# Attention in a two-block transformer kernel: an order of its own for each engine

## The chip, the cores and the metric

The kernel runs on one core of one Trainium2 chip. The metric is the device time of one execution in microseconds (us). The engines named here are PE (TensorE, the matrix multiplier), ACT (ScalarE), DVE (VectorE) and SP (SyncE, which here only issues DMAs). Each engine takes its instructions strictly in the order in which the program lists them, and waits on semaphores of the others.

## The reference

Two transformer blocks in float32 over 256 tokens of width 1024. The part that matters here is the attention of the second block: 16 query heads of 64, 4 key and value heads, a root-mean-square norm of each query and key head, a rotation (rope), softmax, and the output projection.

```python
qkv = h @ w_qkv
q, k, v = jnp.split(qkv, [1024, 1280], axis=-1)
q = rmsnorm(q.reshape(B, S, 16, 64), q_g)
k = rmsnorm(k.reshape(B, S, 4, 64), k_g)
q, k = axial_rope(q, rope), axial_rope(k, rope)
s = jnp.einsum('bqhgd,bkhd->bhgqk', qblk, k) * scale
p = jax.nn.softmax(s, axis=-1)
o = jnp.einsum('bhgqk,bkhd->bqhgd', p, v)
return o.reshape(B, S, 1024) @ w_o
```

Before it stand the first block (gating, two other attentions, a wide feed-forward part), behind it a dense part, a gated linear attention, another dense part, and a final norm.

## The kernel before

**Numbers in two parts.** Weights come from HBM in chunks of 1 MB (128 x 2048 float32, tile `raw`, four slots, loaded by SP). ACT rounds a chunk to `w_hi` (line 580) and DVE subtracts that from the chunk to get `w_lo` (line 1025); both tiles have three slots. Activations are treated alike: `h_hi` by ACT (line 600), `h_lo` by DVE. A product is then three passes on PE: high by high (line 1698), low by high (1699), high by low (1706). An output tile of a projection (128 features x 256 tokens) is 24 such matmuls.

**One list for all engines.** `schedule()` returns one list of steps. Each engine walks through the whole list and carries out the steps for which it has a function under that name, so the list fixes the order on every engine at once. A step such as `att_b` means three different pieces of work that depend on one another, and they stand at one place.

**Attention's steps.** Heads go in 8 pairs, t = 0 to 7.
- `qkv` n: PE projects chunk n (0 keys, 1 values, 2 to 5 queries); with a second number only one of its two tiles. On ACT and DVE the same step rounds weight chunks that come later.
- `q_a` t: ACT takes the query tile out of PSUM (829) and squares it (833). `q_b` c: PE forms head means of two tiles (2209), and DVE adds them up (1480) and rotates both tiles (`turn`, 1467 to 1473). `q_scale` c: ACT makes the factors (854, 856). `k_a`, `k_b`, `k_c`: the same for keys, `k_c` being their rotation.
- `att_a` t: PE computes the scores of the pair into two PSUM banks (2225), DVE takes their maxima (1513, 1518). `att_exps` t: ACT exponentials (865). `att_scale` t: DVE divides by the sums (1525, 1530).
- `att_b` t: PE transposes the weights (2235), ACT copies them out (875). `att_o` t: PE multiplies by the values (2246). `att_y` t: pairs 0 and 1 are copied out by DVE (1536) and rounded later by `split`; from pair 2 on ACT rounds straight from PSUM (600) and DVE forms the low part (1540).
- `heads_out` q, half: PE adds four feature tiles of the output projection into banks 4 to 7, from output weights `wo` q and head pairs 4*(q // 2) + 2*half and the next. On ACT and DVE the step rounds the next chunks of weights. `rescale` (DVE, 1086) and `add_down` (DVE, 1448, with 1067) finish the sum into `x_t`, whose parts feed the dense step `mlp_in` 0 0.

**Banks.** `take` hands out the eight PSUM banks in rotation, and PE waits there until the job that last had the bank has been read. `reserve` takes banks 4 and 5, then 6 and 7, out of the rotation for the output sums. A weight slot is free once PE has used the chunk three before it.

The matmul of one tile, for orientation:

```python
for k in range(KT):
    operand(idx, k)
    high_by_both(dst, wview(w_hi, slot, KT)[:, k, m * P:m * P + P], (h_hi[:, k, :], h_lo[:, k, :]), k == 0)
low_weights(key)
for k in range(KT):
    ins = crossed(dst, wview(w_lo, slot, KT)[:, k, m * P:m * P + P], h_hi[:, k, :], k == KT - 1)
```

Of the kernel before, what the change touches and what calls it, by code (L numbers as in the profile page):

```python
# [42 lines left out]
EARLY = 2  # L43
# [100 lines left out]
def schedule():  # L144
# [31 lines left out]
    for i in range(FF_STEPS + 1):  # L176
# [4 lines left out]
    s += [("qkv", 0), ("quarters", 2), ("qkv", 1, 0), ("sums",), ("qkv", 1, 1), ("k_a", 0), ("k_a", 1),  # L181
          ("qkv", 2, 0), ("r_cols", 3), ("k_b", 0), ("k_b", 1), ("q_a", 0), ("values",), ("qkv", 2, 1), ("q_a", 1),
          ("k_c",), ("q_b", 0), ("q_scale", 0), ("qkv", 3, 0), ("q_a", 2), ("att_a", 0), ("att_exps", 0),
          ("qkv", 3, 1), ("q_a", 3), ("att_a", 1), ("att_exps", 1), ("att_scale", 0), ("q_b", 1), ("q_scale", 1),
          ("qkv", 4, 0), ("att_b", 0), ("att_a", 2), ("att_exps", 2), ("q_a", 4), ("att_scale", 1), ("qkv", 4, 1), ("att_o", 0),
          ("att_y", 0), ("att_b", 1), ("q_a", 5), ("att_a", 3), ("att_exps", 3), ("att_scale", 2), ("q_b", 2), ("q_scale", 2),
          ("qkv", 5, 0), ("att_o", 1), ("att_y", 1), ("att_b", 2), ("q_a", 6), ("att_a", 4), ("att_exps", 4), ("att_scale", 3),
          ("qkv", 5, 1), ("q_a", 7), ("att_o", 2), ("att_b", 3), ("q_turn", 6), ("att_scale", 4), ("split", 4, 0), ("split", 4, 1), ("att_y", 2), ("reserve", 4), ("att_a", 5), ("att_exps", 5), ("q_b", 3), ("q_turn", 7),
          ("q_scale", 3), ("att_o", 3), ("att_b", 4), ("att_y", 3), ("att_a", 6), ("att_exps", 6), ("att_scale", 5),
          ("heads_out", 0, 0), ("rescale", 0), ("att_o", 4), ("att_b", 5), ("att_scale", 6), ("att_y", 4), ("reserve", 6),  # L190
          ("heads_out", 0, 1), ("rescale", 1), ("att_o", 5), ("att_y", 5), ("att_a", 7), ("att_b", 6), ("att_exps", 7),
          ("heads_out", 1, 0), ("att_scale", 7), ("rescale", 2), ("att_o", 6), ("att_b", 7), ("att_y", 6),
          ("heads_out", 1, 1), ("rescale", 3), ("att_o", 7), ("heads_out", 2, 0), ("att_y", 7), ("heads_out", 3, 0),
          ("heads_out", 2, 1), ("heads_out", 3, 1), ("add_down", "wo")]
# [42 lines left out]
def build(nc, a, out, known):  # L237
# [3 lines left out]
    with ctx:  # L241
# [321 lines left out]
        def _(act):  # L563
# [20 lines left out]
            def ahead(key):  # L584
                weights_upto(SPLIT_OF[key] + SPLIT_SLOTS - 1)
# [228 lines left out]
            def heads_out(q, half):  # L814
                if q < 3 and half == 0:
                    ahead(("wo", q))

            def qkv(n, m=0):
                if m == 0:
                    ahead(("qkv", n))  # L820
# [49 lines left out]
            def att_b(t):  # L870
# [8 lines left out]
            def att_y(t):  # L879
                if t >= EARLY:  # L880
                    act.wait_ge(*at("job", "att_o", t))
                    high(4, t, bank("att_o", t)[:, 0:S])
# [84 lines left out]
            def finish():  # L967

                act.wait_ge(*at("w_lo", len(SPLITS) - 1))
                for t in range(TT):  # L970
                    for half in range(2):
# [24 lines left out]
                     "project": project, "heads_out": heads_out, "ff_up": ff_up, "down": down, "qkv": qkv, "q_a": q_a,  # L996
                     "sums": sums, "k_a": k_a, "k_b": k_b, "values": values, "q_scale": q_scale, "att_exps": att_exps, "att_b": att_b,
                     "att_y": att_y, "mlp_up": mlp_up, "mlp_act": mlp_act, "gla": gla, "gla_in": gla_in, "gate": gate, "mix": mix,
# [7 lines left out]
        def _(dve):  # L1006
# [39 lines left out]
            def qkv(n, m=0):  # L1046
                if n == 0:
                    dve.wait_ge(*at("late_const_landed", 0))
                if m == (1 if n == 3 else 0):
                    ahead(("qkv", n))  # L1050

# [36 lines left out]

            def heads_out(q, half):
                if half == 0:  # L1090
                    ahead(("wo", q))
# [383 lines left out]
            def q_b(c):  # L1475
# [7 lines left out]
                if c < 3:  # L1483
                    q_turn(t, 2)

            def q_turn(t, n=1):
# [21 lines left out]
            def att_a(t):  # L1508
# [24 lines left out]
            def att_y(t):  # L1533
                if t < EARLY:
                    dve.wait_ge(*at("job", "att_o", t))
                    dve.tensor_copy(y_t[:, t, :], bank("att_o", t)[:, 0:S]).then_inc(*mark("dve_read", "att_o", t))
                    same(("full", 4, t), ("dve_read", "att_o", t))
                else:
# [103 lines left out]
            def finish():  # L1642

                dve.wait_ge(*at("g_last_landed", 0))
                for t in range(TT):
                    for half in range(2):
# [16 lines left out]
                     "unscaled": unscaled, "sums": sums, "r_cols": r_cols, "rescale": rescale, "heads_out": heads_out,  # L1663
                     "project": project, "ff_up": ff_up, "mlp_act": mlp_act, "add_down": add_down, "q_b": q_b, "q_turn": q_turn,
                     "k_a": k_a, "k_b": k_b, "k_c": k_c, "att_a": att_a, "att_scale": att_scale,
                     "att_y": att_y, "gla_in": gla_in, "gate": gate, "keys": keys, "mix": mix,
# [679 lines left out]
```

## Time and profile before

| | us |
|---|---|
| median of 3 runs | 927.99 |
| lowest, highest | 925.64, 2305.28 |
| the profiled execution's own time | 926.72 |
| its span in the trace | 924.9 |
| PE busy | 901.5 (97%) |
| DVE busy | 620.4 (67%) |
| ACT busy | 495.5 (54%) |

The profiled execution's own time is 1.8 us above its span. Attention lies at about 341 to 438 us of the span: the query, key and value projections begin at 341.3 and the dense part's first matmuls at 437.8. Busy times of PE overlap, since matmuls are pipelined; idle time and the distance from one start to the next say more.

### The profile page before, as it was taken

The page shows a single profiled execution, that of the slowest core. Times are in us where ns is not written, and L with a number is a line of the kernel's source. Part 1 is how long each engine was busy: PE and PEld are TensorE (multiplying, and loading weights), DVE is VectorE, ACT ScalarE, POOL GpSimd, SP SyncE. Part 2 cuts the span into 40 slices and gives each one's busy share as a digit, 9 for nine tenths or more (in the row PEclk, how much of TensorE's full clock was granted, in tenths as well). Part 3 has the DMA queues.
Part 4 walks back from the last instruction along what each step waited for, and adds up shares of the span by engine and source line. Part 5 has one row for each costly group of instructions (what it writes and reads, how often), then busy time and mean ns, then how long its engine had stood idle before and what let it go on. Part 6 is the DMA issues. An engine that isn't in the chain of part 4 may idle for free.

```text
span 924.9 us, 17480 instructions
## 1 busy us (share of the span) xinstructions
PE 901.5 (97%) x7233; PEld 839.5 (91%) x7233; DVE 620.4 (67%) x988; ACT 495.5 (54%) x736; POOL 0.2 (0%) x4
## 2 busy tenths in 40 slices
PE   6999999999999999989999999999999999999997
PEld 4888787999999998779999999999999998888886
DVE  3786666867767686887655555566886756666664
ACT  4449656755555576765634444446666654443333
POOL 0000000000000000000000000000000000000000
PEclk9999999999999999999999999999999999999999
DMA  9997869575555586424465555455443655555541
GB/s 326 362 328 240 292 227 367 163 265 177 171 200 183 202 164 137 92 81 148 163 222 187 183 184 182 143 182 183 137 140 121 196 182 181 183 183 182 182 137 46
DMA packets 133883, 176.34 MB, mean 191 GB/s; under 512 B 20864, under 2 KB 113452, under 8 KB 133804
## 3 DMA queue, kind: packets, MB, share of 16 engines
q1 hardware_dynamic: 132844, 173.05, 57.5%
q10 hardware_dynamic: 960, 2.16, 0.7%
q8 instruction: 58, 0.95, 0.4%
q14 instruction: 21, 0.17, 0.1%
HBM read 174.16 MB, written 1.05 MB: 189 GB/s over the span
## 4 chain that ended last, share of the span: by engine, by line
PE 77%; DVE 8%; ACT 6%; DMA 3%; issue 3%; SPq 2%; ACTq 0%; DVEq 0%
PE psum L1706 23%; PE psum L1698 20%; PE psum L1699 19%; PE psum L1702 4%; PE psum L1703 4%; DVE w_lo L1025 2%; DMA raw<-in_w_in_dram 2%; ACT w_hi L580 2%; DMA raw<-in_w_ada_dram 1%; PE psum L1799 1%; PE psum L2296 1%; PE psum L2225 1%; ACT arena L865 1%; DVE small L1513 1%; DVE h_lo L1067 1%
## 5 line engine op out<-in xcount | busy, mean ns | idle before, releaser
L1698 PE MATMUL psum<-h_hi,w_hi 128*128 128x256 f32 x1352 | 329.1, 283 | 1.6 <-DVE h_lo L1223 0.7
L580 ACT ACTIVATE w_hi<-raw 128x2048 fp32r<-128x2048 f32 x135 | 256.8, 1905 | 132.1 <-PE psum L1706 114.0
L1699 PE MATMUL psum<-h_lo,w_hi 128*128 128x256 f32 x1352 | 324.9, 279 | 0.0
L1025 DVE TENSOR_TENSOR w_lo<-raw,w_hi 128x2048 fp32r<-128x2048 f32 x135 | 304.1, 2278 | 20.9 <-ACT w_hi L580 20.9
L1698 PEld LDWEIGHTS psum<-h_hi,w_hi 128*128 128x128 f32 x1352 | 254.7, 188 | 9.8 <-issue 7.3
L1699 PEld LDWEIGHTS psum<-h_lo,w_hi 128*128 128x128 f32 x1352 | 254.6, 188 | 0.8
L1706 PE MATMUL psum<-h_hi,w_lo 128*128 128x256 f32 x1352 | 186.1, 280 | 1.0 <-DVE w_lo L1025 0.8
L1706 PEld LDWEIGHTS psum<-h_hi,w_lo 128*128 128x128 f32 x1352 | 170.1, 188 | 1.7 <-DVE w_lo L1025 1.6
L1424 DVE SCALAR_TENSOR_TENSOR arena<-psum,rstd 128x256 f32<-128x256 f32 x64 | 26.8, 423 | 133.7 <-PE psum L1706 131.8
L1698 PE MATMUL psum<-a_hi,w_hi 128*128 128x256 f32 x464 | 111.2, 281 | 0.6 <-DVE a_lo L1411 0.4
L1699 PE MATMUL psum<-a_lo,w_hi 128*128 128x256 f32 x464 | 110.8, 279 | 0.0
L1698 PEld LDWEIGHTS psum<-a_hi,w_hi 128*128 128x128 f32 x464 | 87.3, 188 | 1.0 <-issue 1.0
L1699 PEld LDWEIGHTS psum<-a_lo,w_hi 128*128 128x128 f32 x464 | 87.1, 188 | 0.0
L904 ACT ACTIVATE a_hi<-arena 128x256 fp32r<-128x256 f32 x64 | 26.5, 418 | 108.2 <-DVE arena L1424 105.9
L1706 PE MATMUL psum<-a_hi,w_lo 128*128 128x256 f32 x464 | 61.4, 279 | 0.0
L1706 PEld LDWEIGHTS psum<-a_hi,w_lo 128*128 128x128 f32 x464 | 57.5, 188 | 0.0
L1703 PE MATMUL psum<-w_hi,a_lo 128*128 128x512 f32 x128 | 50.7, 396 | 0.0
L1702 PE MATMUL psum<-w_hi,a_hi 128*128 128x512 f32 x128 | 50.6, 396 | 0.0
L1393 DVE SCALAR_TENSOR_TENSOR arena<-psum,cols,arena 128x255 f32<-128x255 f32 x44 | 21.2, 481 | 43.2 <-ACT arena L789 34.0
L1702 PE MATMUL psum<-w_hi,h_hi 128*128 128x256 f32 x144 | 35.8, 288 | 0.0
L1703 PE MATMUL psum<-w_hi,h_lo 128*128 128x256 f32 x144 | 34.8, 281 | 0.0
L1411 DVE TENSOR_TENSOR a_lo<-arena,a_hi 128x256 fp32r<-128x256 f32 x86 | 33.4, 421 | 2.1 <-ACT a_hi L808 0.6
(277 smaller groups left out, 913.4 us busy)
## 6 DMA issues: line engine op xcount, KB each, us to landing
raw<-in_mlp_w_in_dram SPq DMA_DIRECT2D x32, 1024.0 KB, 5.6
raw<-in_mlp_w_out_dram SPq DMA_DIRECT2D x32, 1024.0 KB, 7.2
raw<-in_w_up_dram SPq DMA_DIRECT2D x22, 1024.0 KB, 5.1
raw<-in_w_ada_dram SPq DMA_DIRECT2D x20, 1024.0 KB, 6.9
raw<-in_gla_w_in_dram SPq DMA_DIRECT2D x12, 1024.0 KB, 5.3
raw<-in_w_down_dram SPq DMA_DIRECT2D x11, 1024.0 KB, 5.3
raw<-in_w_in_dram SPq DMA_DIRECT2D x6, 1024.0 KB, 9.0
arena<-in_w_ada_dram SPq DMA_DIRECT2D x4, 1024.0 KB, 12.7
```

The costliest lines, as they stand in the source:

```text
L580: act.activation(chunk(w_hi, m % SPLIT_SLOTS, SPLITS[m]), chunk_raw(r % RAW_SLOTS, SPLITS[m]), ACT.Copy).then_inc(*mark("w_hi", m))
L865: act.activation(att_p[:, 2 * (t % 2) + n, q, :], bank("att", t, n)[:, q * S:(q + 1) * S], ACT.Exp, scale=q_mean[:, q, 2 * t + n:2 * t + n ...
L904: act.activation(a_hi[:, 2 * (i % 2) + f, :], ff_g[:, f, :], ACT.Square)\
L1025: dve.tensor_tensor(chunk(w_lo, m % SPLIT_SLOTS, key), chunk_raw(r % RAW_SLOTS, key), chunk(w_hi, m % SPLIT_SLOTS, key).bitcast(F32), ALU. ...
L1393: dve.scalar_tensor_tensor(out=buf[:, f, 1:S], in0=c[:, 0:S - 1], scalar=col("conv_w1", t), in1=buf[:, f, 1:S], op0=ALU.mult, op1=ALU.add)\
L1411: dve.tensor_tensor(a_lo[:, b, :], full, a_hi[:, b, :].bitcast(F32), ALU.subtract)\
L1424: dve.scalar_tensor_tensor(out=ff_g[:, f, :], in0=bank("mlp_in", layer, i, f)[:, 0:S], scalar=0.0, in1=rstd[:, :], op0=ALU.max, op1=ALU.mult)\
L1698: pe.matmul(dst, high, both[0], start=start, stop=False, skip_group_check=True)
L1699: return pe.matmul(dst, high, both[1], start=False, stop=False, skip_group_check=True)
L1702: pe.matmul(dst, both[0], high, start=start, stop=False, skip_group_check=True)
L1703: return pe.matmul(dst, both[1], high, start=False, stop=False, skip_group_check=True)
L1706: return pe.matmul(dst, left, right, start=False, stop=stop, skip_group_check=True)
```

## The change

`schedule()` lists attention's steps anew, and steps that had stood for work of several engines at one place are split:
- the weights' roundings leave `qkv` and `heads_out` and become steps of their own, `high_of` (ACT) and `low_of` (DVE);
- `att_a` keeps only PE's scores, DVE's maxima become `att_max`; `att_b` keeps PE's transposes, ACT's copies become `att_turned`; `q_b` keeps PE's means, DVE's part becomes `q_mean`, and the rotation is always `q_turn`; `att_y` splits into `high_y` (ACT) and `low_y` (DVE), and keeps only the copies of pairs 0 and 1.

No instruction's operation or operands change; the order on each engine does, and with it the waits and which bank a job gets. The order on PE from the projection of the second query chunk on becomes: both tiles of chunk 3; means 0; scores 0 and 1; means 1; both tiles of chunk 4; transposes 0; scores 2 and 3; values 0; transposes 1; and so on as listed. At the end stand transposes 6 and 7, values 6 and 7, and then three of the eight halves of the output projection.

```diff
-    s += [("qkv", 0), ("quarters", 2), ("qkv", 1, 0), ("sums",), ("qkv", 1, 1), ("k_a", 0), ("k_a", 1),
-          ("qkv", 2, 0), ("r_cols", 3), ("k_b", 0), ("k_b", 1), ("q_a", 0), ("values",), ("qkv", 2, 1), ("q_a", 1),
-          ("k_c",), ("q_b", 0), ("q_scale", 0), ("qkv", 3, 0), ("q_a", 2), ("att_a", 0), ("att_exps", 0),
-          ("qkv", 3, 1), ("q_a", 3), ("att_a", 1), ("att_exps", 1), ("att_scale", 0), ("q_b", 1), ("q_scale", 1),
-          ("qkv", 4, 0), ("att_b", 0), ("att_a", 2), ("att_exps", 2), ("q_a", 4), ("att_scale", 1), ("qkv", 4, 1), ("att_o", 0),
...
-          ("heads_out", 1, 0), ("att_scale", 7), ("rescale", 2), ("att_o", 6), ("att_b", 7), ("att_y", 6),
-          ("heads_out", 1, 1), ("rescale", 3), ("att_o", 7), ("heads_out", 2, 0), ("att_y", 7), ("heads_out", 3, 0),
-          ("heads_out", 2, 1), ("heads_out", 3, 1), ("add_down", "wo")]
+    s += [("qkv", 0), ("quarters", 2), ("low_of", "qkv", 2), ("high_of", "qkv", 3), ("qkv", 1, 0), ("sums",), ("qkv", 1, 1),
+          ("k_a", 0), ("k_a", 1), ("high_of", "qkv", 4), ("low_of", "qkv", 3), ("qkv", 2, 0), ("r_cols", 3), ("k_b", 0),
+          ("k_b", 1), ("q_a", 0), ("values",), ("qkv", 2, 1), ("low_of", "qkv", 4), ("qkv", 3, 0), ("q_turn", 0, 2), ("q_a", 1),
+          ("high_of", "qkv", 5), ("high_of", "wo", 0), ("qkv", 3, 1), ("k_c",), ("q_b", 0), ("low_of", "qkv", 5), ("att_a", 0),
+          ("q_a", 2), ("att_a", 1), ("q_a", 3), ("q_mean", 0), ("att_max", 0), ("q_b", 1), ("q_scale", 0), ("qkv", 4, 0),
+          ("q_mean", 1), ("att_max", 1), ("q_scale", 1), ("att_exps", 0), ("q_turn", 2, 2), ("qkv", 4, 1), ("q_a", 4),
+          ("att_exps", 1), ("att_scale", 0), ("att_b", 0), ("att_scale", 1), ("att_turned", 0), ("att_a", 2), ("q_a", 5),
+          ("att_a", 3), ("att_max", 2), ("high_of", "wo", 1), ("att_o", 0), ("att_max", 3), ("att_exps", 2), ("att_b", 1),
+          ("att_y", 0), ("qkv", 5, 0), ("q_turn", 4, 2), ("att_turned", 1), ("att_exps", 3), ("att_scale", 2), ("q_b", 2),
+          ("att_a", 4), ("q_a", 6), ("att_scale", 3), ("att_o", 1), ("att_b", 2), ("att_y", 1), ("q_mean", 2), ("att_max", 4),
+          ("att_turned", 2), ("qkv", 5, 1), ("q_scale", 2), ("low_of", "wo", 0), ("att_exps", 4), ("att_a", 5), ("high_y", 0),
+          ("high_y", 1), ("att_o", 2), ("att_max", 5), ("q_a", 7), ("att_b", 3), ("low_y", 0), ("att_turned", 3), ("att_scale", 4),
+          ("q_b", 3), ("att_exps", 5), ("att_b", 4), ("q_turn", 6, 1), ("reserve", 4), ("att_o", 3), ("q_mean", 3),
+          ("att_scale", 5), ("att_a", 6), ("high_y", 3), ("att_turned", 4), ("att_b", 5), ("low_y", 1), ("att_max", 6),
+          ("high_y", 2), ("q_scale", 3), ("reserve", 6), ("heads_out", 0, 0), ("low_y", 3), ("att_exps", 6), ("low_y", 2),
+          ("q_turn", 7, 1), ("low_of", "wo", 1), ("heads_out", 0, 1), ("high_of", "wo", 2), ("att_turned", 5), ("rescale", 0),
+          ("att_a", 7), ("att_o", 4), ("att_max", 7), ("att_o", 5), ("att_scale", 6), ("heads_out", 1, 0), ("high_y", 5),
+          ("high_y", 4), ("rescale", 1), ("att_exps", 7), ("low_y", 5), ("rescale", 2), ("heads_out", 1, 1), ("high_of", "wo", 3),
+          ("att_scale", 7), ("low_y", 4), ("low_of", "wo", 2), ("heads_out", 2, 0), ("high_of", "mlp_in", 0, 0),
+          ("low_of", "wo", 3), ("att_b", 6), ("att_turned", 6), ("att_b", 7), ("att_turned", 7), ("att_o", 6), ("att_o", 7),
+          ("high_y", 6), ("low_y", 6), ("heads_out", 3, 0), ("high_y", 7), ("low_y", 7), ("low_of", "mlp_in", 0, 0),
+          ("heads_out", 2, 1), ("rescale", 3), ("heads_out", 3, 1), ("add_down", "wo")]
...
-            def heads_out(q, half):
-                if q < 3 and half == 0:
-                    ahead(("wo", q))
+            def high_of(*key):
+                weights_upto(SPLIT_OF[key])
...
+            def low_of(*key):
+                weights_lo_upto(SPLIT_OF[key])
...
-            def att_a(t):
+            def att_max(t):
```

## Rows read from the trace of the kernel before

**Rows 1.** The page, part 1: busy time and share of the span, by engine.
```profile
PE 901.5 (97%) x7233; PEld 839.5 (91%) x7233; DVE 620.4 (67%) x988; ACT 495.5 (54%) x736; POOL 0.2 (0%) x4
```

**Rows 2.** Busy time in three stretches: length, then PE, PEld, DVE, ACT, POOL, clock, DMA.
```profile
362.80:431.90 69.10, 64.36 (x514) 54.63 (x513) 56.44 (x122) 45.70 (x117) 0.00 (x0) 1.00 0.37 100
...
445.00:700.00 255.00, 253.22 (x2112) 249.40 (x2112) 168.30 (x247) 123.59 (x149) 0.00 (x0) 1.00 0.53 177
```

**Rows 3.** PE's waits from 340 to 445: total, times, longest, in us.
```profile
PE psum L2225 <- ACT arena L865: 1.6, 1, 1.6
PE psum L2235 <- ACT arena L833: 0.9, 1, 0.9
PE psum L2246 <- DVE h_lo L1540: 0.9, 1, 0.9
PE psum L2225 <- DVE arena L1473: 0.9, 2, 0.6
PE psum L2209 <- ACT arena L833: 0.5, 1, 0.5
```

**Rows 4.** Timeline of PE in attention: start, length in us, instruction, count, idle before.
```profile
367.57 1.14 PE L2225 MATMUL psum<-arena 64*128 64x256 f32 x8 [0.24 <-DVE arena L1473]
368.64 0.39 PE L1698 MATMUL psum<-h_hi,w_hi 128*128 128x256 f32 x1
...
371.64 1.14 PE L2225 MATMUL psum<-arena 64*128 64x256 f32 x8
372.71 1.17 PE L2209 MATMUL psum<-const,arena 128*128 128x2 f32 x8
373.74 0.37 PE L1698 MATMUL psum<-h_hi,w_hi 128*128 128x256 f32 x1
...
390.46 1.09 PE L2246 MATMUL psum<-arena 128*64 128x256 f32 x8
391.48 1.09 PE L2235 MATMUL psum<-const,arena 128*128 128x128 f32 x8
392.50 1.14 PE L2225 MATMUL psum<-arena 64*128 64x256 f32 x8
...
429.14 0.28 PE L1698 MATMUL psum<-h_hi,w_hi 128*128 128x256 f32 x1
...
431.94 0.28 PE L1698 MATMUL psum<-h_hi,w_hi 128*128 128x256 f32 x1
...
441.28 2.03 PE L1706 MATMUL psum<-h_hi,w_lo 128*128 128x256 f32 x16
```

**Rows 5.** Timeline of DVE in attention.
```profile
362.08 0.76 DVE L1467 STREAM_SHUFFLE arena<-arena 128x512 f32<-128x512 f32 x1
...
364.65 0.16 DVE L1480 TENSOR_TENSOR q_mean<-psum,r_eps 128x8 f32<-128x8 f32 x1
...
368.77 1.29 DVE L1513 TENSOR_REDUCE small<-psum 128x2 f32<-128x512 f32 x2 [1.25 <-PE psum L2225]
...
370.17 2.29 DVE L1025 TENSOR_TENSOR w_lo<-raw,w_hi 128x2048 fp32r<-128x2048 f32 x1
...
374.45 1.14 DVE L1530 TENSOR_SCALAR arena<-arena,small 128x256 f32<-128x256 f32 x4
...
433.61 0.76 DVE L1448 TENSOR_TENSOR x_t<-psum,x_t 128x256 f32<-128x256 f32 x2 [3.40 <-PE psum L1706]
...
439.65 0.48 DVE L1067 SCALAR_TENSOR_TENSOR h_lo<-x_t,cols,h_hi 128x256 fp32r<-128x256 f32 x1 [0.19 <-ACT h_hi L600]
```

**Rows 6.** Timeline of ACT in attention.
```profile
365.19 1.90 ACT L580 ACTIVATE w_hi<-raw 128x2048 fp32r<-128x2048 f32 x1
...
370.29 0.57 ACT L865 ACTIVATE arena<-psum,small,q_mean 128x256 f32<-128x256 f32 x1 [2.17 <-DVE small L1518]
...
372.47 0.48 ACT L829 ACTIVATE arena<-psum,small 128x256 f32<-128x256 f32 x1
...
378.70 1.07 ACT L875 ACTIVATE arena<-psum 128x512 f32<-128x512 f32 x2
```

More of the change, by code:

```diff
@@ L868, in att_exps, with att_turned @@
                             .then_inc(*(mark("act_read", "att", t, n) if q else mark("att_exp", t, n)))
-            def att_b(t):
+            def att_turned(t):
                 for n in range(2):
@@ L877, in att_b, with high_y @@
                         .then_inc(*mark("act_read", "att_t", t, n))
-            def att_y(t):
-                if t >= EARLY:
+            def high_y(t):
+                if t < EARLY:
+                    split(4, t)
+                else:
                     act.wait_ge(*at("job", "att_o", t))
@@ L995, in _ @@
                      "stick_a": stick_a, "stick_b": stick_b, "win_a": win_a, "win_b": win_b, "win_c": win_c,
-                     "project": project, "heads_out": heads_out, "ff_up": ff_up, "down": down, "qkv": qkv, "q_a": q_a,
-                     "sums": sums, "k_a": k_a, "k_b": k_b, "values": values, "q_scale": q_scale, "att_exps": att_exps, "att_b": att_b,
-                     "att_y": att_y, "mlp_up": mlp_up, "mlp_act": mlp_act, "gla": gla, "gla_in": gla_in, "gate": gate, "mix": mix,
+                     "project": project, "high_of": high_of, "ff_up": ff_up, "down": down, "qkv": qkv, "q_a": q_a,
+                     "sums": sums, "k_a": k_a, "k_b": k_b, "values": values, "q_scale": q_scale, "att_exps": att_exps, "att_turned": att_turned,
+                     "high_y": high_y, "mlp_up": mlp_up, "mlp_act": mlp_act, "gla": gla, "gla_in": gla_in, "gate": gate, "mix": mix,
                      "mixed": mixed, "down_rows": down_rows, "head_root": head_root, "finish": finish}
@@ L1087, in rescale @@
                                              in1=rstd[:, :], op0=ALU.mult, op1=ALU.mult).then_inc(*mark("x_new", 3, k))
-            def heads_out(q, half):
-                if half == 0:
-                    ahead(("wo", q))
             def r_cols(i):
@@ L1473, in turn, with q_means @@
                 dve.tensor_tensor(dst, own, swapped, ALU.add).then_inc(*mark(*event))
-            def q_b(c):
+            def q_means(c):
                 t = 2 * c
@@ L1537, in att_y, with low_y @@
                     same(("full", 4, t), ("dve_read", "att_o", t))
+            def low_y(t):
+                if t < EARLY:
+                    split(4, t)
                 else:
@@ L1662, in _ @@
                      "stick_c": stick_c, "win_a": win_a, "win_b": win_b, "win_d": win_d, "split": split,
[L1663 to L1666, printed above, removed]
+                     "unscaled": unscaled, "sums": sums, "r_cols": r_cols, "rescale": rescale, "low_of": low_of,
+                     "project": project, "ff_up": ff_up, "mlp_act": mlp_act, "add_down": add_down, "q_mean": q_means, "q_turn": q_turn,
+                     "k_a": k_a, "k_b": k_b, "k_c": k_c, "att_max": att_max, "att_scale": att_scale,
+                     "att_y": att_y, "low_y": low_y, "gla_in": gla_in, "gate": gate, "keys": keys, "mix": mix,
                      "mixed": mixed, "head_norm": head_norm, "head_gate": head_gate, "down_rows": down_rows, "finish": finish}
```

13 lines of the change are left out of this document (2 added, 11 removed).

## The prediction

> **What bounds the kernel now.** I read the page's first part, then the busy time by stretch, the waits of PE, and the timelines of the three engines. PE is busy for 97% of the span, ACT and DVE for 54 and 67% [rows 1]: time leaves this kernel only where PE waits or where its instructions stand further apart than they must. The change touches attention alone. The reader is to see that from 362.8, where the second query chunk is projected, to 431.9, where the last two halves of the output projection begin, PE is busy 64.4 of 69.1 us and its clock is full, and that the dense stretch behind has PE busy 253.2 of 255 [rows 2]. Outside attention nothing is to be had; inside, what PE's waits hold. They are five kinds, 4.8 us together: 1.6 for a bank that the exponentials still hold, 0.9 for a bank held by a query tile that ACT is late to read, 0.9 for a bank held by a low part on DVE, 0.9 for rotations, 0.5 for a square [rows 3]. So the wish behind the change can bring about 5 us of 927, or 0.5%, and not more but for gaps between matmuls, below.
>
> **The change part by part.** *Amount of work.* Nothing is added or removed: the same matmuls, roundings and DMAs. DVE has 56.4 us of work in these 69.1, ACT 45.7 [rows 2]. With PE's floor near 64, DVE would be 88% busy. The order decides, and I walk it through, from the point where the lists first part (362.8), with lengths of the timelines from start to start: a projection tile or a half of the output projection 2.80 us behind one like it (429.14 to 431.94) and 3.00 behind a float32 step (368.64 to 371.64); scores 1.07; means 1.03 (372.71 to 373.74); values and transposes 1.02 [rows 4]. DVE: a `w_lo` 2.2, rotation of two tiles 2.57 (362.08 to 364.65), maxima with their small product 1.45, scaling 1.3, a low part 0.4 to 0.5 [rows 5]. ACT: `w_hi` 1.8, a query tile 0.75 (0.48 and a square), the exponentials of a pair 2.2 (370.29 to 372.47), copies of a pair 1.05 [rows 6]; for a high part I take 0.4, as for a low one. For a handover from one engine to another I take 0.2, an estimate from starts that follow the end of what released them.
>
> *Start, 362.8 to 379.* PE does chunk 3 whole, to 368.4, then means 0. The wait of 0.5 before means 0 [rows 3] goes, since its squares are two tiles old. DVE now forms `w_lo` of chunk 4 (2.2) and rotates queries 0 and 1 (2.6) ahead of the keys' rotation (2.6): that ends at 369.5, and scores 0 could start at 369.5, so a wait of about 0.2 stays, as before (0.24). ACT's new place for `w_hi` of output chunk 0 is the queue's one real block: it needs the slot of query chunk 3, which PE frees at 368.4. ACT stands idle from 365.5 to 368.6, with query tiles 2 and 3 queued behind; they end at 371.9. Means 1 could start at 371.8: a wait of 0.25. Scores 0 and 1 are done at 371.8, exponentials 0 run from 374.2 to 376.3 on ACT, four us later than before (370.29 [rows 6]), but PE has chunk 4 whole (2 tiles, to 378.8) to cover them; DVE's scaling 0 reaches its second instruction at 378.2, 0.6 ahead of transposes 0.
>
> *Middle, 379 to 400.* Scores 2 and 3 follow transposes 0. Values 0 at 381.9 have their copies since 380.6; transposes 1 at 383 their scaling since 380.5; chunk 5's first tile covers exponentials 2 and 3 (ACT 383.1 to 388.4, with the copies between). Values 1 take the bank of scores 3 at 389.0, free at 388.6. Transposes 4 start at 398.1, scaled from 397.8 on. The waits of 0.6 (rotation) and 0.9 (query tile 4 read late, a bank of transposes 1) [rows 3] have no like here: rotations end at 377.5 and 386.9 for scores at 379.9 and 388.0.
>
> *End, 400 to 432.* The wait of 0.9 for the low part of pair 2 and that of 1.6 for the scores' banks [rows 3] both came from the six banks left after `reserve`; now transposes 4 and 5 get other banks, scores 6 take banks whose readers (copies 3, means 3) are done by 400, and scores 7 stand behind two halves of the output projection (5.8 us), which cover exponentials 6. Output half 2 0 needs `w_lo` of chunk 2 at 418.7; DVE has it at 418.4. Pairs 6 and 7 end interleaved: copies 6 at 421.4 for values 6 at 421.7, copies 7 at 422.5 for values 7 at 422.7. Half 3 0 (2.8) then covers the last high and low parts. Half 2 1 starts at about 426.7 against 431.94 now. DVE must still form `w_lo` of `mlp_in` 0 0 (2.2) and rescale (0.8) before `add_down`; they end 1.3 after that start, and `add_down` cannot start before 1.67 (433.61 against 431.94 [rows 4, 5]), so it stays as it is, with another 0.9 of cover, as the last low part is ready at 440.1 and its matmuls stand just before 441.28 [rows 4, 5].
>
> *Gaps between matmuls.* A tile behind a float32 step costs 3.00, one behind its like 2.80. Before there are eleven such changes between `means 0` and the end, now six: 5 x 0.2 = 1.0 at most; since a tile behind transposes gains some of it back, I take 0.9, bounds 0 and 1.0.
>
> *DMAs.* A slot of `raw` is reloaded once `w_lo` of its chunk is done. `w_lo` of chunks 4 and 5 come 8 and 8 us earlier, those of `wo` 2, 3 and `mlp_in` 0 0 2 to 6 us earlier on the clock. The DMA share is 0.37 in this stretch [rows 2], and no wait of PE names a load [rows 3]. Priced at nothing; it is hidden by four slots.
>
> *Sum.* Waits gone 4.7 (all five kinds behind 362.8); new or kept waits 0.2 + 0.25, rounded to 0.5; six places where the walk leaves only 0.1 to 0.35 (values 1, transposes 4 and 5, half 2 0, values 6 and 7) get 0.5 together, an estimate, bounds 0 and the longest wait of today, 1.6; gaps 0.9. -4.7 + 0.5 + 0.5 - 0.9 = -4.6. The rest of the kernel is PE in a row and passes this on. Against the profiled execution's own 926.7 (span 924.9 and 1.8 around it) that is 922.1. The runs shown lie from 925.6 to 928.0 beside it, so run to run is worth 1.1 to 1.3 either way.
>
> A row that could be read otherwise: weight loads (PEld) are busy 54.6 of 69.1 here, 79%, but 249.4 of 255 in the dense stretch, 98% [rows 2]. If that were all room, the stage could shrink to 54.6 / 0.98 = 55.9, by 13.2. The float32 steps between the tiles make up the gap: scores, transposes and values start 8 matmuls in 1.02 to 1.07 [rows 4] with narrower loads, whatever the order. I take 4.7 as the room. The Trainium skill (Perfetto Trace Analysis, Identifying the Most-Contended Engine) says that matmul busy time is a poor measure of headroom and weight-load time a good one; by it the sum would be -13.2.
>
> **The rivals.**
> *Half comes back.* The late block of ACT (365.5 to 368.6) is the seed: if exponentials 0 come one `w_hi` (1.8) later than I walked, transposes 0 wait 1.8 - 0.6 = 1.2, and the six tight places some 0.2 each: 2.4 back, 924.5. For it: ACT already waits often for DVE. Against: ACT has 18 us free.
> *Nothing changes.* The waits only move: PE reaches `add_down` earlier and stands there, or scores ahead are of no use as DVE takes the maxima in turn anyway: 926.7. Against: `add_down` waits for PE today by 3.40 [rows 5].
> *Slower.* DVE becomes the bound. Its new order puts most of its items behind something of ACT's (factors for maxima 4, exponentials for each scaling, high parts), and each such wait is DVE time lost. It is slower than before once DVE idles more than 69.1 - 56.4 = 12.7 us in the stage. The walk's stage of 64.5 leaves it 8.1. If that were double, 16.2, the stage would be 72.6, 3.5 longer than now: 930.2. To be slower by 2% it would take 31 us.
> *The loads' room is real.* 926.7 - 13.2 = 913.5.
>
> **How the numbers follow.** Forecast 0.60; half back 0.20; nothing 0.10; slower 0.08; loads 0.02. The predicted time is 922.1. Best case of the terms: -4.7 - 1.0 = -5.7, 921.0, less 1.1 of run to run: 919.9. Upper end: nothing changes, 926.7, and 1.2 of run to run: 927.9. What a measurement of this kernel can tell from no change is about 2%, 18.6 us, and no case but a mishap reaches it: faster 0.01, same 0.98, slower 0.01.
>
> **What would show it.** PE's waits between 362 and the start of `add_down` at 1 us or less, none for a bank held by line 865 or 1540; means 0 without a wait, a short one before scores 0 and one before means 1; half 2 1 about 5 us earlier; DVE busy near 88% of a stage of 64.5; the dense part's matmuls as close as before. It is wrong if new waits of over 1 us stand before transposes 0, transposes 4 or half 2 0, or if the stage shortens and the dense part gives it back.

## The result, and the profile after

| | before | after |
|---|---|---|
| median, us | 927.52 | 918.44 |
| ratio, 95% interval | | 0.9908 (0.9891 to 0.9926) |
| the profiled execution's own time | 926.72 | 918.61 |
| its span | 924.9 | 916.8 |
| attention's length in the trace | 101.94 | 94.79 |
| same kernels again on one chip, medians | 926.0 | 919.1 |

One of the four executions of each kernel in the first comparison took far longer (2305 and 3117 us); it is in the two medians and not in the ratio, and without it the medians are 927.06 and 918.28. The change makes the kernel 9.1 us faster by the medians of the first comparison, and 6.9 us by the second (926.0 against 919.1), where both kernels stand in one set of runs; there the ratio is 0.9919 (0.9897 to 0.9941). Both intervals lie below 1; the gain of 0.8 to 0.9% is less than the 2% that the prediction took for what a measurement can tell. "Attention" here and below runs from its first projection matmul (341.30 before, 341.92 after) to the first matmul of the sums over quarters that follow `add_down` (443.24 and 436.71). The end of that stretch lies 5.7 us behind the first matmuls of the dense part, which run while `add_down` finishes (437.54 before, 431.02 after).

The page's first part, after. PE has 5.4 us less busy time than before, ACT and DVE the same [rows 1]:

```profile
PE 896.1 (98%) x7233; PEld 837.5 (91%) x7233; DVE 620.3 (68%) x988; ACT 495.7 (54%) x736; POOL 0.2 (0%) x4
```

Busy time by stretch (length, PE, PEld, DVE, ACT, POOL, clock, DMA). The first line is the same stretch of the clock as in [rows 2]. The third is the same *work* as that one, to the start of output half 2 1: after, it begins with the first tile of chunk 3 at 363.45, before with means 0 at 362.81, which stood in front of that tile. It takes 61.97 us where before it took 69.13.

```profile
362.80:431.90 69.10, 68.77 (x575) 61.94 (x575) 61.38 (x136) 49.47 (x125) 0.00 (x0) 1.00 0.42 117
445.00:700.00 255.00, 253.78 (x2127) 249.92 (x2126) 168.34 (x250) 124.98 (x151) 0.00 (x0) 1.00 0.53 176
...
363.45:425.42 61.97, 61.64 (x514) 54.81 (x513) 55.11 (x121) 45.82 (x117) 0.00 (x0) 1.00 0.41 111
```

PE's waits from 340 to 445, after (total, times, longest). All five kinds of [rows 3] are gone. One wait is left in attention, 0.33 before scores 0. The `a_lo` row belongs to the dense part (at 444.50; before has it too, 0.44 at 451.02, outside of the window):

```profile
PE psum L1707 <- DVE a_lo L1418: 0.5, 1, 0.5
PE psum L2234 <- issue: 0.3, 1, 0.3
```

The timeline of PE after, at the places that answer to [rows 4] (start, length, count, idle before). Scores 0 and 1 are 16 matmuls in a row, then means 1, then two whole tiles; at the end transposes 6 and 7 in a row, values 6 and 7 in a row, and the halves 3 0 and 2 1:

```profile
369.05 0.95 PE L2218 MATMUL psum<-const,arena 128*128 128x2 f32 x8
370.33 2.07 PE L2234 MATMUL psum<-arena 64*128 64x256 f32 x16 [0.33 <-issue]
372.33 1.05 PE L2218 MATMUL psum<-const,arena 128*128 128x2 f32 x8
373.25 0.36 PE L1707 MATMUL psum<-h_hi,w_hi 128*128 128x256 f32 x1
...
378.94 1.04 PE L2244 MATMUL psum<-const,arena 128*128 128x128 f32 x8
379.90 2.10 PE L2234 MATMUL psum<-arena 64*128 64x256 f32 x16
381.94 1.09 PE L2255 MATMUL psum<-arena 128*64 128x256 f32 x8
...
418.74 1.91 PE L2244 MATMUL psum<-const,arena 128*128 128x128 f32 x16
420.57 2.00 PE L2255 MATMUL psum<-arena 128*64 128x256 f32 x16
422.51 0.39 PE L1707 MATMUL psum<-h_hi,w_hi 128*128 128x256 f32 x1
...
425.42 0.28 PE L1707 MATMUL psum<-h_hi,w_hi 128*128 128x256 f32 x1
```

DVE after, at the start and at the end of the stretch [rows 5]: `w_lo` of chunk 4, the rotation of queries 0 and 1 (first and last instruction), that of the keys (last instruction, to 370.2), and `add_down`:

```profile
362.59 2.29 DVE L1034 TENSOR_TENSOR w_lo<-raw,w_hi 128x2048 fp32r<-128x2048 f32 x1
...
364.80 0.76 DVE L1474 STREAM_SHUFFLE arena<-arena 128x512 f32<-128x512 f32 x1
...
366.76 0.69 DVE L1480 TENSOR_TENSOR arena<-arena 128x512 f32<-128x512 f32 x1
...
369.54 0.69 DVE L1480 TENSOR_TENSOR arena<-arena 128x512 f32<-128x512 f32 x1
...
427.09 0.76 DVE L1455 TENSOR_TENSOR x_t<-psum,x_t 128x256 f32<-128x256 f32 x2 [0.62 <-PE psum L1715]
```

ACT after, in the place that answers to the first row of [rows 6]. It is idle 3.10 us in front of `w_hi` of output chunk 0, as walked:

```profile
369.31 1.91 ACT L588 ACTIVATE w_hi<-raw 128x2048 fp32r<-128x2048 f32 x1 [3.10 <-PE psum L1715]
```

### The profile page after: what moved, and what is told of

It reads as the page before. It is cut to its first block, busy times and chain, and to the rows that moved or that the text cites. A ratio compares the mean times of both kernels' runs of the same rounds, so it can differ in the third digit from the quotient of the medians.

```text
span 916.8 us, 17480 instructions
## 1 busy us (share of the span) xinstructions
PE 896.1 (98%) x7233; PEld 837.5 (91%) x7233; DVE 620.3 (68%) x988; ACT 495.7 (54%) x736; POOL 0.2 (0%) x4
## 3 DMA queue, kind: packets, MB, share of 16 engines
HBM read 174.16 MB, written 1.05 MB: 191 GB/s over the span
## 4 chain that ended last, share of the span: by engine, by line
PE 79%; DVE 6%; DMA 6%; ACT 5%; issue 2%; SPq 2%; ACTq 0%; DVEq 0%
PE psum L1715 23%; PE psum L1707 20%; PE psum L1708 19%; PE psum L1711 4%; PE psum L1712 4%; DVE w_lo L1034 2%; DMA raw<-in_w_in_dram 2%; ACT w_hi L588 2%; DMA arena<-in_w_ada_dram 2%; DMA raw<-in_w_up_dram 1%; PE psum L2234 1%; PE psum L2255 1%; PE psum L1808 1%; PE psum L2244 1%; PE psum L2305 1%
```

## Where the 8.1 us of span went

The two spans differ by 924.9 - 916.8 = 8.1 us. Piece by piece, from the starts of the same instructions in the two traces: the kernel up to attention +0.62, attention -7.15, the first dense part behind it -1.6, the rest 0. The first and third piece are not the kernel's. Up to attention both kernels have one program; and in the second pair of traces, where the spans differ by 6.7 and attention by 7.1, all the rest together makes +0.4 instead of -1.0. In the dense part 96 matmuls take 11.31 us in the first trace of before and 11.20 in the one of after; but the second trace of before (e1) has 11.20 too, and e3, which is the changed kernel but for its tail, has 11.31. So one execution runs that part 1% closer than another, whatever the kernel. What the change does is -7.15 in the first pair of traces (101.94 to 94.79) and -7.10 in the second (101.95 to 94.85), and the medians of one chip, -6.9, agree. About 1 us of the first pair's 8.1 is therefore no part of the change.

## The experiments

In all of them the medians of before on the same chip lay between 925.6 and 926.9. The changed kernel itself (e2, 919.1) was timed beside e1, e3 and e4 only; for the others the ratio to before, and above all the length of attention, is what can be compared with it. The lengths of attention given below are from the profile of each run. The diffs are cut to the steps of `schedule()` that move, and dots stand for the steps between.

**e1 and e2, both kernels again.** No edit.

> The unchanged kernel once more, for a second trace of it. In its first trace the second block's first dense part runs at 11.31 us for 96 matmuls, in the changed kernel's at 11.20, 1.6 us over the part, with the same instructions in the same order. Theory A (it belongs to one execution): this trace shows 11.20 there and a span 1.6 us shorter, about 923.3. Theory B (it belongs to the kernel): 11.31 again, span 924.9. Either way the median is 925.6 to 928 and the waits of PE in attention are the same five kinds, 4.8 us by the trace.

> The changed kernel once more, on the chip of the other runs. 918.4 within 0.6; 11.20 us for 96 matmuls in the first dense part by theory B, by theory A it could be 11.31; the stretch from the third query chunk's tile to the last two output halves takes 62.0 us again.

Measured: e1 926.0, ratio 0.9998 (0.9986 to 1.0009), attention 101.95; e2 919.1, ratio 0.9919 (0.9897 to 0.9941), attention 94.85. The stage's gain repeats to 0.05 us. The dense part runs at 11.20 in both, so its 1.6 us belong to one execution (theory A); the span of e1 is 924.7 all the same and not 923.3, as attention begins 1.4 us later in it.

**e3, the tail in its old order.** From `heads_out` 0 0 on, the steps stand nearly as before (one half of the output projection between any two float32 steps, three halves at the end); everything ahead of it is new.

```diff
-  ("heads_out", 0, 1), ..., ("att_a", 7), ("att_o", 4), ("att_o", 5), ..., ("heads_out", 1, 0), ...
+  ("att_o", 4), ..., ("heads_out", 0, 1), ("att_o", 5), ("att_a", 7), ("att_b", 6), ..., ("heads_out", 1, 0), ...
```

> The changed kernel with the old order from the first half of the output projection on (float32 steps between the halves again, pairs 6 and 7 one after the other). In the kernel before this tail had no wait. Theory 'changes of kind cost': the same matmuls take 0.7 us more there (24.7 against 24.0), without any new wait: 919.1. Theory 'only waits cost': nothing, 918.4. Theory 'the tail's interleaving is what removed waits': over 1.5 us more, with waits named before transposes or values: 920 or more.

Measured: 920.48, ratio 0.9929 (0.9905 to 0.9954); attention 95.60, 0.78 longer than the mean of after's two traces. PE's only wait from 340 to 445 is the one before scores 0:

```profile
PE psum L2237 <- issue: 0.3, 1, 0.3
```

No wait is printed, and still 0.78 us: nearly all of it is what PE's changes between kinds of matmul cost in this tail. Some 0.12 may be a wait too short to be printed, as values 6 take 1.14 from start to start and values 4, at a like place, 1.02. It is the cleanest reading of that term. The median is 1.4 above that of e2, but the dense part of this trace runs at 11.31, so the trace says more than the median.

**e4, new order on PE, roundings of weights at their old places.**

```diff
-  ("low_of", "qkv", 4), ("qkv", 3, 0), ("q_turn", 0, 2), ("q_a", 1), ("high_of", "qkv", 5), ("high_of", "wo", 0), ...
+  ("high_of", "qkv", 5), ("qkv", 3, 0), ("q_turn", 0, 2), ("q_a", 1), ("low_of", "qkv", 4), ("qkv", 3, 1), ("k_c",), ...
```

> The changed kernel with only the weights' roundings put back before the projection step where they stood in the kernel before; PE's order and attention's split steps stay new. Theory 'PE's order takes the waits away': 918.2 to 919.0, waits of PE in attention at most 1 us. Theory 'the roundings' own places do it': at least half of the 5 us of waits comes back, 921 to 923.

**e5, the reverse: old order on PE, roundings at their new places.**

```diff
+  ("low_of", "qkv", 4), ("q_a", 1), ("high_of", "qkv", 5), ("k_c",), ("low_of", "qkv", 5), ("q_b", 0),
+  ("q_mean", 0), ("q_turn", 0, 2), ("q_scale", 0), ("qkv", 3, 0), ...
```

> The kernel before, with PE's order as it was, and only the weights' roundings at the places that they have in the changed kernel (the high part of output chunk 0 behind query tile 3, since its new place would stand in front of two query tiles that this order needs at once). Theory 'the places bring the gain by themselves': 919 to 921. Theory 'place and PE's order only fit together': the low part of query chunk 4 now stands in front of the keys' rotation, which PE's old order needs one tile earlier, so scores 0 wait about 2.4 us where they waited 0.24, later maxima come earlier; 926 to 928, and 4 us more if the clock falls as it did when scores 0 waited 3.5.

Measured: e4 931.84, ratio 1.0054 (1.0033 to 1.0076), attention 108.73; e5 934.62, ratio 1.0096 (1.0079 to 1.0113), attention 110.26. Both halves of the change, as placed here, make the kernel slower, each alone. I had expected e4 at 918 to 923 by either theory, and e5 at 926 to 928, with 4 more if the clock falls; both came out above. DVE's timeline of e4 shows the first loss: it stands 3.36 us for query tile 1, which ACT takes only behind `w_hi` of chunk 5; then `w_lo` of chunk 4 stands in front of the keys' rotation, and scores 0 wait for that.

```profile
365.46 0.01 DVE L1476 LOAD_MASK_SELECT arena<-arena  x1 [3.36 <-ACT arena L838]
...
368.01 2.28 DVE L1036 TENSOR_TENSOR w_lo<-raw,w_hi 128x2048 fp32r<-128x2048 f32 x1
...
372.15 0.69 DVE L1482 TENSOR_TENSOR arena<-arena 128x512 f32<-128x512 f32 x1
```

PE's waits of e4:

```profile
PE psum L2236 <- issue: 3.5, 1, 3.5
PE psum L1709 <- DVE h_lo L1551: 2.2, 2, 1.2
PE psum L2236 <- DVE arena L1482: 1.6, 1, 1.6
```

They make 7.3 us, and e4's attention is 13.9 longer than after's 94.8. Most of the rest is the clock: the granted clock is 0.54 of full speed on the mean of the 11.1 us that begin with scores 0, where it was 1.00 in the 10.9 us before:

```profile
372.90:384.00 11.10, 11.06 (x53) 10.34 (x54) 8.89 (x19) 5.41 (x15) 0.00 (x0) 0.54 0.70 165
362.00:372.90 10.90, 7.43 (x66) 7.35 (x64) 7.47 (x13) 5.00 (x10) 0.00 (x0) 1.00 0.39 88
```

Of the two levels of 1.2 and 2.4 GHz that is the lower one nearly throughout. PE had run at the upper one, had then stood 3.51 us before scores 0, and scores 0 and 1 took 3.24 us instead of 2.00, means 1 1.72 instead of 0.92, the two tiles of chunk 4 8.40 instead of 5.69: 4.8 us more for work that is the same. It falls once more behind the wait of 1.6 before scores 4: 0.53 over the 3.4 us from 397.7, where values 1 and transposes 2 take 3.35 instead of 1.87. e5 has its longest wait at the same place, 4.4 us: the low parts of two chunks stand in front of the queries' rotation, while PE's old order asks for scores 0 before the second tile of chunk 3. The clock falls there too: 0.62 on the mean of the 6.3 us behind that wait, in which scores 0 and a tile take 6.3 instead of the 4.1 of before.

```profile
PE psum L2236 <- DVE arena L1482: 5.1, 2, 4.4
PE psum L2236 <- ACT arena L874: 1.6, 1, 1.6
PE psum L2246 <- DVE arena L1537: 1.4, 2, 0.8
PE psum L2257 <- DVE h_lo L1551: 1.1, 1, 1.1
PE psum L2257 <- ACT arena L874: 1.0, 1, 1.0
PE psum L2220 <- ACT arena L842: 0.5, 1, 0.5
```

So the order of PE and the places of the roundings belong together: these new places suit a PE that asks for scores 0 one tile later. Other places for the old order were not tried.

**e6, one low part later.** `w_lo` of chunk 4 behind the rotation of queries 0 and 1.

```diff
-  ("low_of", "qkv", 4), ("qkv", 3, 0), ("q_turn", 0, 2), ("q_a", 1), ..., ("qkv", 3, 1), ("k_c",), ...
+  ("qkv", 3, 0), ("q_turn", 0, 2), ("q_a", 1), ("low_of", "qkv", 4), ..., ("qkv", 3, 1), ("k_c",), ...
```

> The changed kernel with one step of DVE's moved: the low part of query chunk 4 behind the rotation of queries 0 and 1 and not in front of it. DVE then has nothing to do from 362.6 until query tile 1 is there (364.2), and the low part stands before the keys' rotation. Theory 'it fills a hole': scores 0 start at about 371.9 instead of 370.3, 1.6 us later, 920.5, clock full. Theory 'this place is what the clock hangs on': the clock falls to its lower level behind the wait and the time is 924 or more. If the place does not matter: 918.8.

Measured: 921.14, ratio 0.9954 (0.9938 to 0.9969); attention 96.25, 1.43 more. The wait before scores 0 is 1.67 us against 0.33, with the clock at its upper level all through attention in this trace: the theory that the low part fills a hole is borne out, and the place is worth 1.4. Single runs spread from 920.1 to 924.7, and the trace is of the fastest.

```profile
371.81 2.07 PE L2237 MATMUL psum<-arena 64*128 64x256 f32 x16 [1.67 <-issue]
```

**e7, the keys' rotation first.** Then queries 0 and 1, then `w_lo` of chunk 4.

```diff
-  ("k_b", 1), ("q_a", 0), ("values",), ("qkv", 2, 1), ("low_of", "qkv", 4), ("qkv", 3, 0), ("q_turn", 0, 2), ("q_a", 1),
+  ("k_b", 1), ("k_c",), ("q_a", 0), ("values",), ("qkv", 2, 1), ("qkv", 3, 0), ("q_turn", 0, 2), ("low_of", "qkv", 4), ("q_a", 1),
```

> The changed kernel with DVE's order at the start of attention changed so that nothing is idle: the keys' rotation first (its input is ready at 362.6), then that of queries 0 and 1, then the low part of query chunk 4. Rotations end at about 367.9 instead of 370.1, so the one wait left in attention (0.33 before scores 0) goes: 0.3 to 0.5 us less than the changed kernel, 918.4 on this chip. If maxima 0 and what follows them set the pace, more; if the low part of chunk 4 comes too late (370.1 for 375.2), a wait there.

Measured: 919.02, ratio 0.9925 (0.991 to 0.9939); attention 94.85. The wait before scores 0 is gone and nothing is won: the two tiles of chunk 4 take 5.87 instead of 5.69 from start to start, transposes 0 1.11 instead of 0.97, and scores 1 and means 1 0.14 more together. Scores come 0.4 us earlier, scaling 0 on DVE does not, and PE gives the time back in front of transposes 0.

```profile
369.27 2.10 PE L2236 MATMUL psum<-arena 64*128 64x256 f32 x16
...
378.23 1.18 PE L2246 MATMUL psum<-const,arena 128*128 128x128 f32 x8
379.34 2.10 PE L2236 MATMUL psum<-arena 64*128 64x256 f32 x16
```

**e8, only ACT's roundings at their old places; e10, only the one of chunk 5 of them.**

```diff
 e8:  -  ("q_a", 1), ("high_of", "qkv", 5), ("high_of", "wo", 0), ("qkv", 3, 1), ...
      +  ("high_of", "qkv", 5), ("qkv", 3, 0), ("q_turn", 0, 2), ("q_a", 1), ..., ("q_scale", 0), ("high_of", "wo", 0), ("qkv", 4, 0), ...
 e10: -  ("q_turn", 0, 2), ("q_a", 1), ("high_of", "qkv", 5), ...
      +  ("q_turn", 0, 2), ("high_of", "qkv", 5), ("q_a", 1), ...
```

> The changed kernel with only ACT's roundings (high parts from query chunk 5 on) put back before the projection steps where they stood; DVE's low parts stay at the new places. Theory 'DVE's places were what cost 12.7 us': about 0.7 us more than the changed kernel, as query tile 1 comes one rounding later (scores 0 at 371.0): 919.5. Theory 'ACT's places': 925 or more, with waits of 2 us before scores 0.

> The changed kernel with one step of ACT's moved: the high part of query chunk 5 in front of query tile 1 and not behind it. Query tile 1 then comes 1.3 us later (365.5), the rotation of queries 0 and 1 and that of the keys behind it end 0.8 to 1 us later, and scores 0 start at about 371.2: 1.2 us of wait for 0.33, 919.9 if the clock stays up; 4 us more if this alone makes it fall as with all of ACT's roundings at their old places (there a wait of 1.5 was followed by the lower level).

Measured: e8 924.19, ratio 0.9983 (0.9971 to 0.9994), single runs from 922.9 to 927.4, attention 103.91 in the profiled one, the slowest; e10 922.89, ratio 0.9963 (0.995 to 0.9976), 921.1 to 925.1, attention 97.83 in the profiled one, the fastest. In both, query tile 1 is read late and scores 0 wait 1.54 us; and in both the clock falls behind that wait (in e10 to 0.54 on the mean of the 3.7 us from 371.0). The busy time of e8 ahead of the scores and in the 10.3 us from there (the clock is the number behind POOL), then PE's timeline of e10:

```profile
360.00:371.20 11.20, 9.70 (x83) 9.56 (x81) 8.49 (x15) 7.09 (x15) 0.00 (x0) 1.00 0.78 188
371.20:381.50 10.30, 10.26 (x49) 9.55 (x50) 8.66 (x19) 4.82 (x13) 0.00 (x0) 0.54 0.43 103
```

```profile
371.05 3.73 PE L2234 MATMUL psum<-arena 64*128 64x256 f32 x16 [1.54 <-issue]
374.72 1.05 PE L2218 MATMUL psum<-const,arena 128*128 128x2 f32 x8
```

Scores 0 and 1 take 3.67 us from start to start instead of 2.00, and that is more than the wait itself added (1.2). One `w_hi` of 1.9 us, moved by one place on an engine that has 16 us free in the stage, costs 3.0 in attention, and by the ratios to before about 4 in the median. That is the second case of what I expected of e10, 919.9 and 4 more if the clock falls.

e8's question was whose places matter in e4. ACT's alone cost 9.1 us of attention; DVE's, added to them in e4, the other 4.8 of the 13.9. Of the 9.1 the wait before scores 0 makes 1.2, the lower clock behind it 4.7, a wait of 1.4 for exponentials before scores 4 another 1.4, and a second fall of the clock behind that (0.52 over the 3.5 us from 395.7) 1.6.

**e9, other banks.** The rotation behind `reserve` 4 hands scores 6 the banks of scores 5.

```diff
-                ring["set"], ring["n"] = (1, 2, 3, 6, 7, 0) if first == 4 else range(4), 0
+                ring["set"], ring["n"] = (1, 6, 7, 2, 3, 0) if first == 4 else range(4), 0
```

> The changed kernel with one line of the bank rotation changed: after the first reservation the order of banks is 1, 6, 7, 2, 3, 0, so that scores 6 get the banks of scores 5, as in the kernel before, where this cost the longest wait, 1.6 us. Theory 'it is the banks that took this wait away': about 1.3 to 1.6 us more than the changed kernel, 920.5. Theory 'scores 5 and their exponentials now stand early enough': the exponentials end at 399.5 in the trace and scores 6 start at 399.5, so a wait of 0.1 to 0.4 and 919.2.

Measured: 920.32, ratio 0.9933 (0.9916 to 0.9949); attention 95.12, 0.3 more; values 3 take 1.21 instead of 1.05, and no wait for a bank is printed. (The median's 1.2 above e2 is within the two intervals, and this trace's dense part runs at 11.31.) The steps are early enough that the banks hardly matter. The wait of 1.6 [rows 3] is gone because exponentials 5 are done by then, not because scores 6 got other banks, as the prediction put it.

**e11, without ACT's idle 3.1.** e7, and `w_hi` of output chunk 0 behind query tile 3.

```diff
-  ("high_of", "qkv", 5), ("high_of", "wo", 0), ("qkv", 3, 1), ..., ("q_a", 3), ("q_mean", 0), ...
+  ("high_of", "qkv", 5), ("qkv", 3, 1), ..., ("q_a", 3), ("high_of", "wo", 0), ("q_mean", 0), ...
```

> The kernel with the keys' rotation first, and in addition ACT's rounding of output chunk 0 behind query tile 3 and not in front of query tile 2, so that ACT no longer stands for 3.1 us on a slot that PE has not freed. Theory 'the block ahead of means 1 is what ate the 0.4 us that the keys' place had won': attention takes 94.4 us and not 94.85, median 0.4 lower than the changed kernel, 918.5 on this chip. Theory 'the block costs nothing, the 0.4 went elsewhere': 94.85. Theory 'exponentials 0 and 1 come later by one rounding': a wait of up to 1 us before transposes 0, 95.5.

Measured: 918.39, ratio 0.9914 (0.9898 to 0.9931); attention 0.2 longer than after's, by the stretch from chunk 2's second tile to its end (76.49 against 76.25), of which 0.1 is the pace of that execution (the last two halves take 2.83 each and not 2.80). The 0.4 did not come back: chunk 4's two tiles and transposes 0 take 7.13 instead of 6.66. ACT is idle 3.10 us all the same, one instruction further on: the square of query tile 2 waits for means 0, which are due at the same moment.

```profile
369.61 0.38 ACT L842 ACTIVATE arena<-psum 128x256 f32<-128x256 f32 x1 [3.10 <-PE psum L2220]
```

The block that my rival was built on is no block: without it ACT stands there too.

**e12, and `w_lo` of chunk 5 behind scaling 0,** so that DVE reaches that sooner.

```diff
-  ("q_b", 0), ("low_of", "qkv", 5), ("att_a", 0), ..., ("att_scale", 0), ("att_b", 0), ("att_scale", 1), ...
+  ("q_b", 0), ("att_a", 0), ..., ("att_scale", 0), ("low_of", "qkv", 5), ("att_b", 0), ("att_scale", 1), ...
```

> The kernel before this one (keys' rotation first, no block on ACT) with the low part of query chunk 5 taken from in front of maxima 0 on DVE and put behind scaling 0. In the last trace scores 0 and 1 are done at 371.5, but DVE takes their maxima from 372.1 on, behind that low part, and transposes 0 start 0.33 late and run 0.15 long, on scaling 0; no wait is printed for either. Theory 'DVE's chain from maxima 0 to scaling 0 sets transposes 0': both go, attention takes 94.3 to 94.5 us and not 94.85, median 918. Theory 'the 0.5 is PE's own change of kind': 94.8. If the low part now delays maxima 2 too much: a wait before means 2 or scores 4, 95 or more.

Measured: 919.05, ratio 0.9927 (0.991 to 0.9943); the same stretch 77.08, 0.6 more than e11. In front of transposes 0 the time is won (tiles 5.73, transposes 0.97, against 6.02 and 1.11), and it is lost at scores 4. DVE's low part now delays scaling 1 and with it the maxima of pair 2 (382.17 against 381.17 after), ACT's exponentials 2 and 3 follow 0.7 later, and a bank of pair 3 is what scores 4 take:

```profile
388.20 1.14 PE L2236 MATMUL psum<-arena 64*128 64x256 f32 x8 [0.92 <-ACT arena L874]
```

No variant is told apart from the changed kernel as a gain: e7 and e11 come nearest, with ratios inside its first interval.

## Why the prediction was right and where it was not

The direction and the mechanism were right: five kinds of waits go, PE fills the stage, the dense part passes the gain on. The time was 3.5 us too high for the profiled execution (922.1 against 918.6), and the result lies 1.5 below the range. Of the 3.5, attention is 2.55 (-7.15 against -4.6), and the early and the dense part of one execution about 1. That 1 is chance; without it the execution would have taken 919.6, still under the range, as is e2's 919.1. So terms of the sum failed, and above all one: the changes between kinds of matmul. The sum's stretch, to the start of half 2 1, took 69.13 us before (from means 0) and 61.97 after (from chunk 3's first tile) for the same work, and there each term can be measured from start to start:

| term | predicted | measured |
|---|---|---|
| waits gone | -4.7 | -5.29 |
| new waits and tight places | +0.5 + 0.5 | +0.40 |
| changes between kinds of matmul | -0.9 | -2.27 |
| sum | -4.6 | -7.16 |

**The waits gone were read too small.** I added up the printed idle times of [rows 3]. PE's matmuls are pipelined: each is printed 0.28 to 0.40 us long where the next starts 0.117 behind it, so a printed wait begins only at the modelled end of the last one. From start to start, against the likest step without a wait, the six waits cost 0.55, 0.29, 0.68, 1.10, 1.01 and 1.67, where 0.50, 0.24, 0.61, 0.91, 0.86 and 1.60 are printed: 5.29 for 4.7. The longest of them, for example: transposes 4 to scores 6 is 2.69, where transposes 2 to scores 4 is 1.02 (391.48 to 392.50 [rows 4]).

```profile
402.63 1.09 PE L2235 MATMUL psum<-const,arena 128*128 128x128 f32 x8
...
405.32 1.14 PE L2225 MATMUL psum<-arena 64*128 64x256 f32 x8 [1.60 <-ACT arena L865]
```

For some of the six the trace of before has no step at quite the same place, and another choice moves this row by 0.1 or 0.2, at the cost of the last one. Where PE's time is counted by starts, its waits must be too.

**The new waits were overpriced.** One came, before scores 0, 0.33 as printed and 0.40 from start to start, where the walk had put 0.2; the 0.25 before means 1 did not, and of the 0.5 for six tight places 0.1 at most (transposes 4 take 1.11, others in front of a float32 step 1.02). DVE and ACT kept the walk's pace. The places are tight all the same: e7 gives back in front of transposes 0 what it wins before scores 0, and e12 at scores 4 what it wins before transposes 0.

**The changes of kind were the term that failed,** -0.9 with 1.0 as its bound, and 2.27 measured. The projection tiles alone give 1.19: 12 of them take 35.54 us before, the wait in one of them taken off, and 34.35 after, as 2.80 stands more often for 2.98 and 3.00. The bound missed that float32 steps get cheaper too, 1.08 together: scores in pairs take 2.00 to 2.03 for 2 x 1.07, transposes in pairs 1.83, values in pairs 1.93 for 2 x 1.02, and transposes in front of a tile 0.85. Some 0.12 of the 1.08 is no change of kind but a wait in means 1 of before that no view prints (1.03, against 0.91 after; I had taken the 1.03 for the price of means). Only part of this stood in the trace of before, where transposes in front of a half of the output projection take 0.85 and those in front of a float32 step 1.02; two float32 steps of one kind never follow one another there. I had read one kind of change of the several, the tile's. e3 shows it with no printed wait in play: the old tail costs 0.78.

**Checkpoints of the walk.** One reading was off without touching the sum: at 362.8 in the trace of before means 0 begin, and the first tile of chunk 3 starts only at 364.28. Counted with the 0.63 by which the stage begins later in the trace of after: scores 0 forecast at 370.1 to 370.3, found at 370.33. ACT idle 3.1 from 365.5 to 368.6, found 3.10. Exponentials 0 forecast at 374.8, found at 374.37. Half 2 1 forecast 5 us earlier, found 6.5 (431.94 to 425.42), 7.2 with that offset. `add_down` forecast 1.67 behind half 2 1, found 1.67 (427.09). DVE forecast at 88% of the stage, found busy 55.11 of 61.97 us, 89%. DMAs: no wait of PE on a load, the share 0.41 against 0.37.

**The rivals.** *Half comes back* needed exponentials 0 to come 1.8 later than walked; they came 0.4 earlier, and e11 shows that ACT's block isn't one. *Nothing changes*: attention is 7.15 shorter in the trace. *Slower* did not happen, but e4 and e5 show its mechanism close by: DVE's 3.36 us for one query tile, and behind a wait of 3.5 a lower clock, which was no part of the case as I worked it out. It is more than my price of a wait, and not what I warned of. Both are other kernels than the one predicted. *The loads' room is real*: weight loads are now busy 54.81 of the 61.97 us of the same work, 88%, against 79% before and 98% in the dense part. So 7.2 of those 13.2 us were room: the reading that I set aside was right in that there was more than the waits I counted, and its 913.5 was too low. The Trainium skill (Perfetto Trace Analysis, Identifying the Most-Contended Engine) holds weight-load time to be the better measure of headroom than matmul busy time; this trace agrees on the direction, not on the size.

**What stays open.** Why the dense part of one execution runs 1% closer than that of another is not settled; it is not this change. Nor is it settled which waits bring the clock down. 1.54 us before scores 0 did in the traces of e8 and e10 and 1.4 before scores 4 in e8; 1.67 before scores 0 in e6 did not, nor did 1.60 before scores 6 in before. The single runs of e6, e8 and e10 spread over 4.0 to 4.5 us, those of e7, e11 and e12 over 0.6 to 1.8. A clock that falls in some executions would do that, and the mean granted clock of each whole execution points that way: in e10 it is 0.992 in the slowest (925.12) and 0.997 in two of the three fastest (921.75 and 921.78), in e6 0.993 and 0.994 in the two slowest and 0.997 in the others. But these means take in the start of the kernel, by which the runs of before spread as widely (0.993 to 0.999 on e10's chip), so they suggest it and do not show it.

## What to carry to other kernels

Where one engine is 97% busy, count in starts: the distance from one step's start to the next, against the same step elsewhere without a wait. It holds the whole of a wait, and also what a change between kinds of matmul costs: here printed waits gave 4.7 us, starts 5.3 for the same waits and another 2.3, nearly all for the changes of kind. Splitting a step by engine lets each engine have an order of its own, and that order pays when each engine's next item is ready; half of such a change can be worse than none (e4, e5). What the splitting is worth with the old order kept, no run shows. Once the large waits were gone here, the single moves tried won nothing more: e7 and e12 gave back at the next step what they had won at this one, and e11 left ACT's idle time as it was.

## What the runs showed of the hardware

- A wait among float32 steps can cost more behind it than in itself. Behind 1.54 us without a matmul in e8, the granted clock was 0.54 over the next 10.3 us, and two tiles took 8.43 us instead of 5.69; behind 1.54 in e10 it cost 1.67 us in the next 16 matmuls alone. PE had been at the upper level (1.00 over the 11.2 us before) and is at the lower one nearly throughout after. Longer is not always worse: behind 1.67 us in e6 the clock stayed at 1.00.
- The start differs between executions of one program: the mean granted clock of the first 40 us was 0.96 and 0.91 in the two traces of before, 1.00 and 0.91 in the two of after, with the same instructions there.
- PE pays for a change between the projections' matmuls and the float32 ones on both sides: 24 projection matmuls take 2.80 us behind their like and 2.88 to 3.00 behind a float32 step, and eight transposes 0.85 in front of a tile and mostly 1.02 in front of scores or values (0.97 between a tile and scores).
